# A decoder trunk's differential heads: their norm from sums with tokens on partitions, a reciprocal of eight columns, and a spread by a product with diagonals

## The chip, the cores and the metric

The kernel runs on one core of a Trainium2 chip. The metric is the device time of one execution in microseconds (us), the median of several runs.

## What is computed

Two layers of a decoder trunk over 256 tokens with 1024 features. A layer has a token mixer with three branches (latent attention with 8 heads, differential attention with 4 heads, a convolution module), merged by gates, and a gated MLP. The change touches one statement, the norm of the differential heads' output:

```python
o_b = causal_block_attention(qd, kd, vd, 1.0 / math.sqrt(DIFF_HD), lambda p: p[:, :, 0] - lam * p[:, :, 1])
o_b = rms_norm(o_b, diff_subln_g) * (1.0 - lambda_init)
y_b = o_b.transpose(0, 2, 1, 3).reshape(bsz, s, DIFF_HEADS * DIFF_VD) @ w_out_diff
```

`rms_norm` divides each token's 128 features of one head by the root of the mean of their squares (plus 1e-6) and multiplies by a gain per feature.

## The kernel before, in words

**Tiling.** Activations lie with features on the 128 partitions and tokens along the free dimension. Every weight is streamed once through four slots in chunks of up to 128x2048 (1 MB). A chunk goes four ways: SP loads it into `raw`; ScalarE copies it to `wH` (`high`, L661), which keeps the upper bits; VectorE subtracts to get the rest, `wL` (`low`, L915); TensorE multiplies three times, upper by upper, upper by lower and lower by upper (`blocks`, L1368 to L1370, or L1391 to L1393). SP reloads a slot when TensorE has finished with the chunk four before.

**Order.** The order is written out by hand: each engine runs through the chunks n of a layer in a loop over the two layers. In step n ScalarE and VectorE first split chunk n + 2 and then do what tables such as `SCORES_AT`, `TRANSPOSE_AT`, `VALUES_AT`, `TAPS_AT` and `STATS_AT` put into that step, while TensorE multiplies chunk n (`chunk`), then does `attention`, then `statistic`, then products for the modulation rows (`ada_at`, L1310), most of which run in the first layer only. In the mixer chunks 13 to 32 come in groups of five for two latent heads: queries (n = 13, 18, 23, 28), a gate, keys and values (n = 15, 20, 25, 30; 128x512, TensorE's products of 128 columns L1564 to L1566), and two gates. TensorE needs 48 products for a gate chunk and 18 for a query chunk. VectorE also does the 31 taps of the depthwise convolution, six or eight instructions a step (`taps`, L1002), until step 26.

**The norm before.** The four heads' outputs stand in `oB` and their squares in `oBq` (ScalarE, L746 and L747). Two heads at a time, in chunk 17 and in chunk 22:

- TensorE multiplies the squares by a 128x128 matrix of ones (L1416): `ST`, one bank of PSUM, then holds the sum of each token and head, the same in all 128 partitions, for 512 columns (two heads of 256 tokens).
- ScalarE takes the root into `rdev` (L762, after loading its table).
- VectorE, one step later (18, 23), inverts the 512 columns (L1060) and scales the heads by gain and reciprocal into `oBq` (L1061, semaphore `sub_y`).
- ScalarE makes the upper part `oBH` in step 19 or 24 (L773), VectorE the lower part `oBL` in step 20 or 25 (L1066). Both are needed by the output product, from chunk 33 on.

The bank `ST` and the tile `rdev` serve in turn all the uses in `ST_USES`; the semaphores `st_full` and `st_read` count them, so a use added to the list shifts the counts of those behind it.

Of the kernel before, what the change touches and what calls it, by code (L numbers as in the profile page):

```python
# [29 lines left out]
ALU = mybir.AluOpType  # L30
ACT = mybir.ActivationFunctionType
AX = mybir.AxisListType

P = 128
# [24 lines left out]
LAT = 0  # L59
# [20 lines left out]
TR_USES = ["Rq0", "Rk0", "TD0", "Rq1", "TD1", "Rk1", "TD2", "TD3", "TM0A", "TM0B", "TM1A", "TM1B", "TM2A", "TM2B",  # L80
           "TM3A", "TM3B"]
OB_USES = ["V0", "PD0", "V1", "PD1", "PD2", "PD3", "PM0", "PM1", "PM2", "PM3"]
ST_USES = ["N1", "LAT", "SUB0", "SUB1", "LNS", "LNQ", "N2"]
SC_USES = ["D0", "D1", "D2", "D3", "M0", "M1", "M2", "M3"]

ROPED = ["Rq0", "Rk0", "Rq1", "Rk1", "RM0", "RM1", "RM2", "RM3"]
# [5 lines left out]
VALUES_AT = {9: "PD0", 11: "PD1", 14: "PD2", 16: "PD3", 21: "PM0", 26: "PM1", 31: "PM2", 35: "PM3"}  # L92
ROTATE_AT = {4: ["Rq0"], 5: ["Rk0"], 7: ["Rkr"], 9: ["Rq1"], 10: ["Rk1"], 15: ["RM0"], 20: ["RM1"], 25: ["RM2"],
             30: ["RM3"]}
STATS_AT = {3: "LAT", 17: "SUB0", 22: "SUB1", 27: "LNS", 29: "LNQ"}

TAPS_AT = {8 + i: (0, 1 + 30 * i // 9, 1 + 30 * (i + 1) // 9) for i in range(9)}
TAPS_AT.update({17 + i: (1, 1 + 3 * i, 4 + 3 * i) for i in range(10)})
# [95 lines left out]
FREE = 1  # L194
# [37 lines left out]
class Chain:  # L232
# [5 lines left out]
    def link(self, ins, behind=0):  # L238

        ins.then_inc(self.sem, 1)  # L240
        self.n += 1
        self.eng.wait_ge(self.sem, self.base + self.n - behind)


def trunk_kernel(nc, x, c, positions, ada_w, ada_b, norm1_g, w_in, q_norm_g, w_uq, kv_norm_g, w_ukv, w_out_mla,
# [3 lines left out]
    with stack:  # L249
        def sb(name, shape, dt=F32, where=stack):  # L250
            return where.enter_context(nc.sbuf_tensor(name, shape, dt))
# [4 lines left out]
        def sem(name):  # L256
            return stack.enter_context(nc.semaphore(name))
# [20 lines left out]
        ones = sb("ones", [P, P])  # L278
        eps = sb("eps", [P, 1])
# [9 lines left out]
        sub_g = sb("sub_g", [P, 1])  # L289
# [5 lines left out]
        rdev = sb("rdev", [P, 512])  # L295
        ident = cst[:, C_ID:C_ID + P]

        nmax = sb("nmax", [P, 4])
        esum = sb("esum", [P, 4])
        rsum = sb("rsum", [P, 4])  # L300
        first = ExitStack()
        rows = sb("rows", [P, 9, P], F32, first)
        lam_in = sb("lam_in", [P, LAYERS, 4, HD], F32, first)
# [39 lines left out]
        oB = buf[:, CT:CT + HEADS_D, :]  # L343
        ln_th = buf[:, CT:2 * CT, :]
        oBq = latq[:, 0:HEADS_D, :]
# [16 lines left out]
        sums = [ups[:, i:i + 2, :, :].rearrange("p a k t -> p (a k t)") for i in (0, 2)]  # L362
# [11 lines left out]
        ST = bank("ST")  # L374
# [12 lines left out]
        st_full, st_read = sem("st_full"), sem("st_read")  # L387
# [10 lines left out]
        x_ready, sq_ready, xn_ready, h_hi, h_lo = sem("x_ready"), sem("sq_ready"), sem("xn_ready"), sem("h_hi"), sem("h_lo")  # L398
        lat_y, lat_hi, lat_lo = sem("lat_y"), sem("lat_hi"), sem("lat_lo")
        roped, nb_ready, w_ready = sem("roped"), sem("nb_ready"), sem("w_ready")  # L400
        o_hi, sub_y, sub_hi, sub_lo = sem("o_hi"), sem("sub_y"), sem("sub_hi"), sem("sub_lo")
        conv_done, cen_ready, cen_sq, ln_y, ln_t, ln_u, ln_hi, ln_lo = (
            sem(n) for n in ("conv_done", "centred", "centred_sq", "ln_y", "ln_t", "ln_u", "ln_hi", "ln_lo"))
        m_ready, m_hi, m_lo = sem("merged"), sem("merged_hi"), sem("merged_lo")
# [198 lines left out]
        def _(act):  # L603
# [31 lines left out]
            def squares(l, which):  # L635

                for k in range(DT):
                    if which == 0:
                        act.wait_ge(x_ready, l * DT + k + 1)
                    elif k % 2 == 0:  # L640
# [14 lines left out]
                           scale=-1.0).then_inc(s_table, 1)  # L655
# [40 lines left out]
            def mixer_step(l, n):  # L696
# [58 lines left out]
                if use == "LAT":  # L755
                    st_done(l, use)
                    act.activation(rdev[:, 0:T], ST[:, 0:T], ACT.Sqrt, bias=eps[:, :], scale=1.0 / QR)
                    act.activation(rdev[:, T:2 * T], ST[:, T:2 * T], ACT.Sqrt, bias=eps[:, :],
                                   scale=1.0 / KVR).then_inc(st_read, 1)
                elif use in ("SUB0", "SUB1"):  # L760
                    st_done(l, use)
                    act.activation(rdev[:, :], ST[:, :], ACT.Sqrt, bias=eps[:, :], scale=1.0 / P).then_inc(st_read, 1)  # L762
                elif use == "LNQ":
                    st_done(l, use)
                    act.activation(rdev[:, 0:T], ST[:, 0:T], ACT.Sqrt, bias=eps[:, :], scale=1.0 / CONV_CH).then_inc(st_read, 1)
                if n == 5:
                    act.wait_ge(lat_y, l + 1)
                    act.activation(latH[:, :, :].rearrange("p k t -> p (k t)"), lat[:, :, :].rearrange("p k t -> p (k t)"),
                                   ACT.Copy).then_inc(lat_hi, 1)
                if n in (19, 24):  # L770
                    i = (19, 24).index(n)
                    act.wait_ge(sub_y, l * 2 + i + 1)
                    act.activation(oBH[:, 2 * i:2 * i + 2, :].rearrange("p k t -> p (k t)"),  # L773
                                   oBq[:, 2 * i:2 * i + 2, :].rearrange("p k t -> p (k t)"), ACT.Copy).then_inc(sub_hi, 1)
                if n == 28:
# [91 lines left out]
        def _(dve):  # L867
# [50 lines left out]
            def flat(t):  # L918
                return t.rearrange("p k t -> p (k t)")

            def norm(l, which):

                dve.wait_ge(st_read, FREE + l * len(ST_USES) + (1, 7)[which])
                link(dve.reciprocal(rdev[:, 0:T], rdev[:, 0:T]))
                for k in range(DT + 2):
                    if k < DT:
                        dve.scalar_tensor_tensor(xn[:, k, :], xT[:, k, :], gs[:, which, k:k + 1], rdev[:, 0:T], ALU.mult,
                                                 ALU.mult).then_inc(xn_ready, 1)
                    if k >= 2:
                        j = k - 2  # L930
                        dve.wait_ge(h_hi, l * 2 * DT + which * DT + j + 1)
                        dve.scalar_tensor_tensor(hL[:, j, :], xn[:, j, :], mod[:, 3 * which * DT + j:3 * which * DT + j + 1],  # L932
                                                 hH[:, j, :].bitcast(F32), ALU.add, ALU.subtract).then_inc(h_lo, 1)
# [76 lines left out]
            def mixer_step(l, n):  # L1010
# [45 lines left out]
                if n in (18, 23):  # L1056

                    i = (18, 23).index(n)
                    dve.wait_ge(st_read, FREE + l * len(ST_USES) + 3 + i)
                    link(dve.reciprocal(rdev[:, :], rdev[:, :]))  # L1060
                    dve.scalar_tensor_tensor(flat(oBq[:, 2 * i:2 * i + 2, :]), flat(oB[:, 2 * i:2 * i + 2, :]), sub_g[:, :],  # L1061
                                             rdev[:, :], ALU.mult, ALU.mult).then_inc(sub_y, 1)
                if n in (20, 25):
                    i = (20, 25).index(n)
                    dve.wait_ge(sub_hi, l * 2 + i + 1)
                    dve.tensor_tensor(flat(oBL[:, 2 * i:2 * i + 2, :]), flat(oBq[:, 2 * i:2 * i + 2, :]),  # L1066
                                      flat(oBH[:, 2 * i:2 * i + 2, :]).bitcast(F32), ALU.subtract).then_inc(sub_lo, 1)
                if n in TAPS_AT:
                    taps(*TAPS_AT[n])
                if n == 27:  # L1070

                    dve.wait_ge(st_full, l * len(ST_USES) + 5)
                    dve.tensor_scalar(rdev[:, 0:T], ST[:, 0:T], -1.0 / CONV_CH, None, ALU.mult).then_inc(st_read, 1)
                    dve.wait_ge(st_read, FREE + l * len(ST_USES) + 5)
                    dve.wait_ge(conv_done, l + 1)
                    for k in range(0, CT, 2):
                        ins = dve.tensor_tensor(cv[:, k:k + 2, :], cv[:, k:k + 2, :],
                                                rdev[:, 0:T].unsqueeze(1).broadcast_to([P, 2, T]), ALU.add)
                    ins.then_inc(cen_ready, 1)
                if n == 30:  # L1080
                    dve.wait_ge(st_read, FREE + l * len(ST_USES) + 6)
                    link(dve.reciprocal(rdev[:, 0:T], rdev[:, 0:T]))
                    for t in range(CT):
                        ins = dve.scalar_tensor_tensor(latq[:, t, :], cv[:, t, :], vec[:, V_LNG + t:V_LNG + t + 1],
                                                       rdev[:, 0:T], ALU.mult, ALU.mult)
                    ins.then_inc(ln_y, 1)
# [194 lines left out]
        def _(pe):  # L1281
            def after(s, count):
                pe.wait_ge(s, count)
# [77 lines left out]
            def free(l, s, uses, use):  # L1361
                after(s, FREE + l * len(uses) + uses.index(use))
# [35 lines left out]
            def statistic(l, use):  # L1398

                if use == "LAT":  # L1400
                    for u in range(3):
                        after(pb_read[u % 2], FREE + l * (PB_USES // 2) + u // 2 + 1)
                    sums = [(latq[:, 0:QT, :], QT, 0), (latq[:, QT:QT + KVT, :], KVT, T)]
                elif use in ("SUB0", "SUB1"):
                    i = int(use[3])
                    after(ob_read, FREE + l * len(OB_USES) + OB_USES.index(("PD1", "PD3")[i]) + 1)
                    sums = None
                elif use == "LNS":
                    after(conv_done, l + 1)
                    sums = [(cv[:, :, :], CT, 0)]  # L1410
                else:
                    after(cen_sq, l + 1)
                    sums = [(latq[:, 0:CT, :], CT, 0)]
                free(l, st_read, ST_USES, use)
                if sums is None:
                    pe.matmul(ST[:, :], ones[:, :], oBq[:, 2 * i:2 * i + 2, :].rearrange("p k t -> p (k t)"), start=True,  # L1416
                              stop=True).then_inc(st_full, 1)
                    return
                for src, kt, at in sums:
                    for k in range(kt):  # L1420
                        ins = pe.matmul(ST[:, at:at + T], ones[:, :], src[:, k, :], start=(k == 0), stop=(k == kt - 1))  # L1421
                ins.then_inc(st_full, 1)
# [256 lines left out]
```

## Time and profile before

| | |
|---|---|
| median of 3 runs | 1023.75 us (1021.88 to 1024.07) |
| the profiled execution | 1024.04 us, of which the span of its instructions is 1022.2 us |
| TensorE (PE) | 969.3 us busy, 95% |
| VectorE (DVE) | 765.0 us busy, 75% |
| ScalarE (ACT) | 519.4 us busy, 51% |
| loads and stores | 202.23 MB, mean 198 GB/s |

Engines appear as PE (products), PEld (TensorE's weight loads, which overlap products), DVE, ACT, POOL and SP. L1060 is line 1060 of the kernel. In a line of the timeline stand the start, the duration, the engine, the line, the operation with what it writes and reads, and in brackets the idle time before it and what ended that. The ends of products are modelled, and a product of two 32-bit operands that aren't of the reduced kind appears as two records.

### The profile page before, as it was taken

Reading aid. Unit: us, or ns where it says so; the run is one execution under the profiler, and the core shown is the slowest. Engines: PE = TensorE matmul, PEld = TensorE weight load, DVE = VectorE, ACT = ScalarE, POOL = GpSimd, SP = SyncE. Lnnn points to the kernel's source line nnn. Section 1 sums busy time; section 2 is a strip of 40 time slices with the busy share of each in tenths; the row PEclk is TensorE's granted clock in tenths of the full one; section 3 lists DMA queues with packets and bytes.
Section 4 is the critical chain, followed back from the end, with each engine's and each line's share of the span. In section 5 each row is a group of like instructions: output and inputs, shape, how many; then the busy total and the mean of one; then the engine's idle time right before and its main releaser. Section 6 shows DMA issues by size and latency. Waiting matters only on the chain.

```text
span 1022.2 us, 20227 instructions
## 1 busy us (share of the span) xinstructions
PE 969.3 (95%) x7745; PEld 910.1 (89%) x7745; DVE 765.0 (75%) x1129; ACT 519.4 (51%) x724; POOL 18.1 (2%) x23
## 2 busy tenths in 40 slices
PE   3699999999999999999998999999999999999997
PEld 2498899889888999999988999988988899999997
DVE  2448889995585787889876698999659578888634
ACT  2555345647444555654245554565743465555432
POOL 5000000000000000000000000000000000000001
PEclk9799999999999999999999999999999999999999
DMA  8865545546694455956993544334669535555551
GB/s 305 305 195 177 173 157 177 189 152 218 230 354 147 162 169 167 347 188 240 375 361 90 164 140 134 118 118 132 226 231 360 173 128 187 181 165 170 197 170 42
DMA packets 138951, 202.23 MB, mean 198 GB/s; under 512 B 3416, under 2 KB 114148, under 8 KB 138852
## 3 DMA queue, kind: packets, MB, share of 16 engines
q1 hardware_dynamic: 138501, 200.68, 58.6%
q8 instruction: 65, 1.06, 0.4%
q14 instruction: 34, 0.28, 0.1%
q10 hardware_dynamic: 351, 0.21, 0.1%
HBM read 199.83 MB, written 1.05 MB: 197 GB/s over the span
## 4 chain that ended last, share of the span: by engine, by line
PE 70%; DVE 15%; issue 9%; DMA 2%; SPq 2%; ACT 2%; DVEq 1%; ACTq 0%
PE PB L1368 15%; PE PB L1370 14%; PE PB L1369 14%; DVE wL L915 5%; DVE buf L1002 3%; PE SC L1368 2%; PE SC L1370 2%; PE SC L1369 2%; DMA raw<-in_w_in 2%; DVE ups L1177 1%; DVE rdev L1060 1%; PE PB L1391 1%; PE ST L1421 1%; PE MI L1310 1%; PE TR L1370 1%
## 5 line engine op out<-in xcount | busy, mean ns | idle before, releaser
L1368 PE MATMUL PB<-hH,wH 128*128 128x256 f32 x1376 | 395.8, 288 | 9.5 <-DVE wL L915 9.4
L915 DVE TENSOR_TENSOR wL<-raw,wH 128x2048 fp32r<-128x2048 f32 (+3 forms) x152 | 323.1, 2127 | 92.0 <-ACT wH L661 89.8
L1369 PE MATMUL PB<-hL,wH 128*128 128x256 f32 x1376 | 389.2, 283 | 0.0
L1370 PE MATMUL PB<-hH,wL 128*128 128x256 f32 x1376 | 389.2, 283 | 0.0
L661 ACT ACTIVATE wH<-raw 128x2048 fp32r<-128x2048 f32 (+3 forms) x152 | 268.3, 1782 | 129.5 <-DMA raw<-in_w_down 58.3
L1368 PEld LDWEIGHTS PB<-hH,wH 128*128 128x128 f32 x1376 | 263.7, 192 | 20.4 <-issue 11.1
L1369 PEld LDWEIGHTS PB<-hL,wH 128*128 128x128 f32 x1376 | 263.9, 192 | 0.8 <-issue 0.7
L1370 PEld LDWEIGHTS PB<-hH,wL 128*128 128x128 f32 x1376 | 263.7, 192 | 0.0
L1177 DVE SCALAR_TENSOR_TENSOR ups<-PB,vec,ups 128x254 f32<-128x254 f32 (+1 forms) x176 | 72.9, 476 | 48.8 <-ACT ups L807 48.5
L1002 DVE SCALAR_TENSOR_TENSOR buf<-G,vec,buf 128x256 f32<-128x256 f32 x240 | 98.2, 480 | 0.3
L807 ACT ACTIVATE ups<-PB,vec 128x256 f32<-128x256 f32 x88 | 44.9, 561 | 56.5 <-PE PB L1370 41.5
L1391 PE MATMUL PB<-hH,wH 128*128 128x256 f32 x192 | 57.2, 298 | 17.0 <-DVE hL L932 14.1
L1391 PEld LDWEIGHTS PB<-hH,wH 128*128 128x128 f32 x192 | 38.2, 199 | 20.5 <-DVE hL L932 13.9
L1392 PE MATMUL PB<-hL,wH 128*128 128x256 f32 x192 | 55.7, 290 | 0.0
L1393 PE MATMUL PB<-hH,wL 128*128 128x256 f32 x192 | 55.6, 290 | 0.0
L1368 PE MATMUL SC<-gH,wH 128*128 128x256 f32 x176 | 50.2, 285 | 0.1
L1370 PE MATMUL SC<-gH,wL 128*128 128x256 f32 x176 | 49.8, 283 | 0.0
L1369 PE MATMUL SC<-gL,wH 128*128 128x256 f32 x176 | 49.8, 283 | 0.0
L738 ACT ACTIVATE G<-PB 128x512 f32<-128x512 f32 x24 | 14.4, 598 | 58.1 <-PE PB L1370 58.1
L815 ACT ACTIVATE gH<-ups 128x512 f32 (+1 forms) x22 | 13.9, 633 | 57.5 <-DVE ups L1184 57.5
L1392 PEld LDWEIGHTS PB<-hL,wH 128*128 128x128 f32 x192 | 38.3, 199 | 0.0
L1393 PEld LDWEIGHTS PB<-hH,wL 128*128 128x128 f32 x192 | 38.2, 199 | 0.0
(261 smaller groups left out, 1645.5 us busy)
## 6 DMA issues: line engine op xcount, KB each, us to landing
raw<-in_w_in SPq DMA_DIRECT2D x48, 1024.0 KB, 5.4
raw<-in_w_up SPq DMA_DIRECT2D x44, 1024.0 KB, 5.1
ada<-in_ada_w SPq DMA_DIRECT2D x40, 1024.0 KB, 8.4
raw<-in_w_down SPq DMA_DIRECT2D x22, 1024.0 KB, 4.9
ada_pre<-in_ada_w SPq DMA_DIRECT2D x8, 1024.0 KB, 11.6
raw<-in_w_o SPq DMA_DIRECT2D x8, 1024.0 KB, 8.2
raw<-in_w_out_diff SPq DMA_DIRECT2D x4, 1024.0 KB, 5.4
raw<-in_w_out_conv SPq DMA_DIRECT2D x4, 1024.0 KB, 6.9
```

What stands on the lines that cost most here:

```text
L661: act.activation(wH[s][:, 0:size], raw[s][:, 0:size], ACT.Copy).then_inc(w_hi, 1)
L738: act.activation(G[:, 2 * g:2 * g + 2, :].rearrange("p k t -> p (k t)"), b[:, :], ACT.Tanh, scale=0.5).then_inc(pb_read[u % 2], 1)
L807: ins = act.activation(dst[:, t, :], pb[:, t * T:(t + 1) * T], ACT.Identity, bias=vec[:, bass.ds(V_FB + col + 4 * r, 1)], scale=vec[:, bas ...
L915: dve.tensor_tensor(wL[s][:, 0:size], raw[s][:, 0:size], wH[s][:, 0:size].bitcast(F32), ALU.subtract).then_inc(w_lo[s], 1)
L1002: ins = dve.scalar_tensor_tensor(cv[:, t, :], up_pad[:, t, k:k + T], vec[:, V_CW + k * CT + t:V_CW + k * CT + t + 1], cv[:, t, :], ALU.mul ...
L1177: ins = dve.scalar_tensor_tensor(dst[:, t, lag:], pb[:, t * T:(t + 1) * T - lag], tap(k, t), dst[:, t, lag:], ALU.mult, ALU.add)
L1368: pe.matmul(out, a, xh(k), start=first and k == 0, stop=False, skip_group_check=True)
L1369: pe.matmul(out, a, xl(k), start=False, stop=False, skip_group_check=True)
L1370: ins = pe.matmul(out, b, xh(k), start=False, stop=last and k == kt - 1, skip_group_check=True)
L1391: pe.matmul(out, a, xh(k), start=k == 0 and t == 0, stop=False, skip_group_check=True)
L1392: pe.matmul(out, a, xl(k), start=False, stop=False, skip_group_check=True)
L1393: ins = pe.matmul(out, b, xh(k), start=False, stop=k == kt - 1, skip_group_check=True)
```

## The change

The sums are now taken with tokens on partitions: for each of the two heads and each half of the tokens the squares are the stationary operand and two columns of ones the moving one, four products that leave eight columns in `ST`. ScalarE takes the root of these eight columns into a new tile `rtok`. VectorE, in the step where it inverted 512 columns, inverts eight and multiplies the identity by the roots' inverses, which gives four 128x128 diagonals in `rdev` (new semaphore `sub_diag`). Two chunks after the sums (a chunk after the diagonals' step), in chunk 19 or 24, TensorE multiplies the diagonals by the matrix of ones, which puts each token's reciprocal into all partitions of `ST` again (new uses `SPREAD0`, `SPREAD1`). The scaling on VectorE moves from step 18 to 20 (23 to 25) and reads the reciprocals from `ST`; the upper part on ScalarE moves from step 19 to 21 (24 to 26); the lower part on VectorE from step 20 to 22 (25 to 27). Counts of `st_full` and `st_read` shift by the two new uses (left out below).

```diff
-ST_USES = ["N1", "LAT", "SUB0", "SUB1", "LNS", "LNQ", "N2"]
+ST_USES = ["N1", "LAT", "SUB0", "SPREAD0", "SUB1", "SPREAD1", "LNS", "LNQ", "N2"]
-STATS_AT = {3: "LAT", 17: "SUB0", 22: "SUB1", 27: "LNS", 29: "LNQ"}
+STATS_AT = {3: "LAT", 17: "SUB0", 19: "SPREAD0", 22: "SUB1", 24: "SPREAD1", 27: "LNS", 29: "LNQ"}
+        rtok = sb("rtok", [P, 8])
...
                 elif use in ("SUB0", "SUB1"):
                     st_done(l, use)
-                    act.activation(rdev[:, :], ST[:, :], ACT.Sqrt, bias=eps[:, :], scale=1.0 / P).then_inc(st_read, 1)
+                    act.activation(rtok[:, :], ST[:, 0:8], ACT.Sqrt, bias=eps[:, :], scale=1.0 / P).then_inc(st_read, 1)
...
-                if n in (19, 24):
-                    i = (19, 24).index(n)
-                    act.wait_ge(sub_y, l * 2 + i + 1)
+                if n in (21, 26):
+                    i = (21, 26).index(n)
+                    act.wait_ge(st_read, FREE + l * len(ST_USES) + 4 + 2 * i)
                     act.activation(oBH[:, 2 * i:2 * i + 2, :].rearrange("p k t -> p (k t)"),
                                    oBq[:, 2 * i:2 * i + 2, :].rearrange("p k t -> p (k t)"), ACT.Copy).then_inc(sub_hi, 1)
...
                 if n in (18, 23):
 
                     i = (18, 23).index(n)
-                    dve.wait_ge(st_read, FREE + l * len(ST_USES) + 3 + i)
-                    link(dve.reciprocal(rdev[:, :], rdev[:, :]))
-                    dve.scalar_tensor_tensor(flat(oBq[:, 2 * i:2 * i + 2, :]), flat(oB[:, 2 * i:2 * i + 2, :]), sub_g[:, :],
-                                             rdev[:, :], ALU.mult, ALU.mult).then_inc(sub_y, 1)
+                    dve.wait_ge(st_read, FREE + l * len(ST_USES) + 3 + 2 * i)
+                    link(dve.reciprocal(rtok[:, :], rtok[:, :]))
+                    dve.tensor_tensor(rdev[:, :].rearrange("p (j t) -> p j t", j=4),
+                                      ident.unsqueeze(1).broadcast_to([P, 4, P]),
+                                      rtok[:, 0:8:2].unsqueeze(2).broadcast_to([P, 4, P]), ALU.mult).then_inc(sub_diag, 1)
                 if n in (20, 25):
                     i = (20, 25).index(n)
+                    dve.wait_ge(st_full, l * len(ST_USES) + 4 + 2 * i)
+                    dve.scalar_tensor_tensor(flat(oBq[:, 2 * i:2 * i + 2, :]), flat(oB[:, 2 * i:2 * i + 2, :]), sub_g[:, :],
+                                             ST[:, :], ALU.mult, ALU.mult).then_inc(st_read, 1)
+                if n in (22, 27):
+                    i = (22, 27).index(n)
                     dve.wait_ge(sub_hi, l * 2 + i + 1)
                     dve.tensor_tensor(flat(oBL[:, 2 * i:2 * i + 2, :]), flat(oBq[:, 2 * i:2 * i + 2, :]),
                                       flat(oBH[:, 2 * i:2 * i + 2, :]).bitcast(F32), ALU.subtract).then_inc(sub_lo, 1)
...
                     after(ob_read, FREE + l * len(OB_USES) + OB_USES.index(("PD1", "PD3")[i]) + 1)
-                    sums = None
+                    free(l, st_read, ST_USES, use)
+                    for j in range(4):
+                        h, a = 2 * i + j // 2, j % 2
+                        ins = pe.matmul(ST[:, 2 * j:2 * j + 2], oBq[:, h, a * P:(a + 1) * P], ones[:, 0:2], start=True,
+                                        stop=True, skip_group_check=True)
+                    ins.then_inc(st_full, 1)
+                    return
+                elif use in ("SPREAD0", "SPREAD1"):
+                    after(sub_diag, l * 2 + int(use[6]) + 1)
+                    free(l, st_read, ST_USES, use)
+                    pe.matmul(ST[:, :], ones[:, :], rdev[:, :], start=True, stop=True).then_inc(st_full, 1)
+                    return
...
-                if sums is None:
-                    pe.matmul(ST[:, :], ones[:, :], oBq[:, 2 * i:2 * i + 2, :].rearrange("p k t -> p (k t)"), start=True,
-                              stop=True).then_inc(st_full, 1)
-                    return
```

## Rows read from the trace of the kernel before

**Rows 1.** The page, part 1: busy time of each engine, its share, instructions.

```profile
PE 969.3 (95%) x7745; PEld 910.1 (89%) x7745; DVE 765.0 (75%) x1129; ACT 519.4 (51%) x724; POOL 18.1 (2%) x23
```

**Rows 2.** The page, part 4: the chain that ended last, share of the span by line.

```profile
PE PB L1368 15%; PE PB L1370 14%; PE PB L1369 14%; DVE wL L915 5%; DVE buf L1002 3%; PE SC L1368 2%; PE SC L1370 2%; PE SC L1369 2%; DMA raw<-in_w_in 2%; DVE ups L1177 1%; DVE rdev L1060 1%; PE PB L1391 1%; PE ST L1421 1%; PE MI L1310 1%; PE TR L1370 1%
```

**Rows 3.** TensorE's waits, 620 to 830 us: total, times, longest (us).

```profile
PE PB L1368 <- DVE wL L915: 4.7, 3, 2.3
```

**Rows 4.** Timeline of TensorE around chunks 21, 26 (both layers) and 31 (second).

```profile
181.15 0.28 PE L1566 MATMUL PB<-wL,latH 128*128 128x128 f32 x1
182.50 0.38 PE L1368 MATMUL PB<-hH,wH 128*128 128x256 f32 x1 [1.07 <-DVE wL L915]
...
209.13 0.28 PE L1566 MATMUL PB<-wL,latH 128*128 128x128 f32 x1
210.37 0.39 PE L1368 MATMUL PB<-hH,wH 128*128 128x256 f32 x1 [0.97 <-DVE wL L915]
...
669.99 0.28 PE L1566 MATMUL PB<-wL,latH 128*128 128x128 f32 x1
672.52 0.38 PE L1368 MATMUL PB<-hH,wH 128*128 128x256 f32 x1 [2.25 <-DVE wL L915]
...
697.96 0.28 PE L1566 MATMUL PB<-wL,latH 128*128 128x128 f32 x1
700.39 0.39 PE L1368 MATMUL PB<-hH,wH 128*128 128x256 f32 x1 [2.16 <-DVE wL L915]
...
728.44 0.28 PE L1566 MATMUL PB<-wL,latH 128*128 128x128 f32 x1
728.55 0.33 PE L1368 MATMUL PB<-hH,wH 128*128 128x256 f32 x1
```

**Rows 5.** Timeline of VectorE, second layer, steps 18, 19, 21 and 22.

```profile
663.67 3.35 DVE L1060 RECIPROCAL rdev<-rdev 128x512 f32<-128x512 f32 x1
667.06 0.75 DVE L1061 SCALAR_TENSOR_TENSOR latq<-buf,sub_g,rdev 128x512 f32<-128x512 f32 x1
667.73 2.46 DVE L1002 SCALAR_TENSOR_TENSOR buf<-G,vec,buf 128x256 f32<-128x256 f32 x6
670.11 2.29 DVE L915 TENSOR_TENSOR wL<-raw,wH 128x2048 fp32r<-128x2048 f32 x1
...
681.88 1.15 DVE L974 TENSOR_REDUCE nmax<-SC 128x1 f32<-128x128 f32 x4
...
685.31 2.29 DVE L915 TENSOR_TENSOR wL<-raw,wH 128x2048 fp32r<-128x2048 f32 x1
```

**Rows 6.** VectorE's groups by line: busy us, mean ns, idle before.

```profile
L1108 DVE SCALAR_TENSOR_TENSOR xn<-G,PB 128x512 f32<-128x512 f32 x16 | 10.9, 684 | 3.3 <-PE PB L1370 2.8
L953 DVE TENSOR_TENSOR qD<-qraw,cos 128x512 f32<-128x512 f32 x8 | 5.5, 684 | 0.0
L983 DVE RECIPROCAL rsum<-esum 128x4 f32<-128x4 f32 x16 | 2.8, 175 | 0.0
```

**Rows 7.** Timeline of TensorE: the sums in chunk 17, and four two-column products.

```profile
658.56 0.28 PE L1370 MATMUL PB<-hH,wL 128*128 128x256 f32 x1
658.68 1.02 PE L1416 MATMUL ST<-latq,ones 128*128 128x512 f32 x2
659.14 0.68 PE L1368 MATMUL PB<-latH,wH 128*128 128x256 f32 x1
659.65 0.28 PE L1369 MATMUL PB<-latL,wH 128*128 128x256 f32 x1
...
303.38 0.28 PE L1393 MATMUL PB<-hH,wL 128*128 128x256 f32 x1
303.50 0.95 PE L1328 MATMUL MI<-halves,ada_rows 128*128 128x2 f32 x8
304.31 0.36 PE L1368 MATMUL PB<-hH,wH 128*128 128x256 f32 x1
304.52 0.28 PE L1369 MATMUL PB<-hL,wH 128*128 128x256 f32 x1
```

**Rows 8.** Timeline of ScalarE, second layer: the split copies for chunks 21 and 24.

```profile
664.45 1.92 ACT L661 ACTIVATE wH<-raw 128x2048 fp32r<-128x2048 f32 x1 [1.58 <-DMA raw<-in_w_in]
...
679.65 1.91 ACT L661 ACTIVATE wH<-raw 128x2048 fp32r<-128x2048 f32 x1
```

More of the change, by code:

```diff
@@ L400, in trunk_kernel @@
         roped, nb_ready, w_ready = sem("roped"), sem("nb_ready"), sem("w_ready")
-        o_hi, sub_y, sub_hi, sub_lo = sem("o_hi"), sem("sub_y"), sem("sub_hi"), sem("sub_lo")
+        sub_diag = sem("sub_diag")
+        o_hi, sub_hi, sub_lo = sem("o_hi"), sem("sub_hi"), sem("sub_lo")
         conv_done, cen_ready, cen_sq, ln_y, ln_t, ln_u, ln_hi, ln_lo = (
@@ L921, in norm @@
             def norm(l, which):
-                dve.wait_ge(st_read, FREE + l * len(ST_USES) + (1, 7)[which])
+                dve.wait_ge(st_read, FREE + l * len(ST_USES) + (1, 9)[which])
                 link(dve.reciprocal(rdev[:, 0:T], rdev[:, 0:T]))
@@ L1070, in mixer_step @@
                 if n == 27:
-                    dve.wait_ge(st_full, l * len(ST_USES) + 5)
+                    dve.wait_ge(st_full, l * len(ST_USES) + 7)
                     dve.tensor_scalar(rdev[:, 0:T], ST[:, 0:T], -1.0 / CONV_CH, None, ALU.mult).then_inc(st_read, 1)
-                    dve.wait_ge(st_read, FREE + l * len(ST_USES) + 5)
+                    dve.wait_ge(st_read, FREE + l * len(ST_USES) + 7)
                     dve.wait_ge(conv_done, l + 1)
@@ L1080, in mixer_step @@
                 if n == 30:
-                    dve.wait_ge(st_read, FREE + l * len(ST_USES) + 6)
+                    dve.wait_ge(st_read, FREE + l * len(ST_USES) + 8)
                     link(dve.reciprocal(rdev[:, 0:T], rdev[:, 0:T]))
```

## The prediction

> **What bounds the kernel now.** I read the page first: TensorE is busy for 95% of the span and VectorE for 75% [rows 1], so time is to be had only where TensorE waits. The share of the chain by line comes next [rows 2]: VectorE's reciprocal L1060, four instructions in the whole program, holds 1% of the span by itself. So in some stretch the chain runs through VectorE, and the line that the change removes lies on it. It would be wrong to book those four times 3.35 us as the gain: a piece on the chain is worth only the wait that it causes on the engine that is full otherwise. The list of TensorE's waits shows how much that is: between 620 and 830 us (the second layer) it waits three times, 4.7 us, for VectorE's weight splits L915 [rows 3].
>
> The timeline of TensorE says where [rows 4]. In each layer the first product of chunk 21 and of chunk 26 waits for L915. The idle column gives 1.07 and 0.97 us in the first layer, 2.25 and 2.16 us in the second. That column understates it: it counts from the end that is modelled for the product before, 0.28 us after its start, while such products follow each other every 0.11 us. I count from start to start. Blocked, the step from the last product of chunk 20 or 25 to the next chunk takes 1.35, 1.24, 2.53 and 2.43 us; the same step without a wait, at chunk 30 to 31, takes 0.11 us. TensorE loses 1.24 + 1.13 + 2.42 + 2.32 = 7.1 us. The first layer loses less because there TensorE has further work of its own in chunks 18 and 23 (the modulation rows).
>
> Why VectorE is late stands in its timeline [rows 5]: it is never idle here. In step 18 the reciprocal at 663.67 and the scaling at 667.06 come between the split for chunk 20 and six taps, and the split that chunk 21 waits for starts only at 670.11.
>
> **The change, part by part.** Worked at the first wait of the second layer; there are four such places.
>
> *Removed and moved on VectorE.* Step 18 loses the reciprocal of 512 columns (3.35 us) and the scaling (0.75 us). It gains a reciprocal of 8 columns; L983 with 4 columns takes 0.175 us and 512 columns take 3.35 [rows 5, 6], so 0.2 us. It gains a product of the identity with eight roots, both operands spread by a stride of zero. The trace shows no such operand pair. The nearest row is L953, 128x512 with one operand spread, 0.68 us [rows 6], which I take. From below it can't gain; from above I allow the 3.35 us of the reciprocal, the slowest 512 columns here. So step 18 shrinks from 6.4 us to about 3.2 us: 663.67 + 0.2 + 0.7 = 664.6, six taps (2.4 from start to start) to 667.0, split of chunk 21 (2.29) to 669.3. The scaling comes back in step 20, reading PSUM; L1108 reads PSUM at 128x512 in 0.68 us against 0.75 for L1061 [rows 5, 6], so no extra. The low half moves from step 20 to 22. In all VectorE does 2.5 us less in five steps.
>
> *Added on TensorE.* The sum over channels was one product with 512 moving columns, two records. From the product before it to the second product after it lie 1.09 us; less two regular steps of 0.12 that is 0.85 us [rows 7]. The spread has the same form and so costs 0.85 us. The sums with tokens on partitions are four products with 128x128 weights and two columns. Their form is there, in L1328 (four products, eight records): 1.14 us less 0.24, so 0.90 us [rows 7]. Net per use: 0.90 + 0.85 - 0.85 = 0.90 us, four uses 3.6 us, none of it hidden, as TensorE is full in these chunks.
>
> The Trainium skill, "TensorE: Matmul & The Clock Gate", section "Back-to-back issue gap", puts an isolated product of up to 64 columns at about 60 cycles, 25 ns. By that the eight records would take an estimated 0.2 us where L1328 takes 0.90, and the sum would be some 2.8 us lower; the measured row decides.
>
> *ScalarE.* The root covers 8 columns instead of 512 (less, counted as nothing: the split copy behind it waits for its transfer anyway, 1.58 us [rows 8]). The high half moves from step 19 to 21, behind the value product's copy and ahead of the split copy for chunk 24, which therefore moves back by some 0.6 us from 679.65 to 680.3 and ends at 682.2; VectorE wants it at 685.31 [rows 5, 8], or 2.5 us sooner once it is ahead, 682.8. So that is covered, by 0.6 us; without that cover the split waits by what is lacking.
>
> *New waits.* The spread waits for the diagonals, ready at about 664.6. TensorE gets there after chunks 18 and 19, 18 + 48 products of 0.12 us behind 659.65 [rows 7], so after 667.5: 3 us of cover. If it went, chunk 20 and all behind it on TensorE would stand. The scaling in step 20 waits for the spread; VectorE reaches it past 674, some 5 us after it; behind it stand taps and the split for chunk 23. The high half on ScalarE waits for the scaling; behind it stands the split copy named above. The queues of SP and POOL get and lose nothing; each weight load keeps its chunk.
>
> *Sum.* TensorE is ready for chunk 21 at 669.99 + 0.11 + 0.90 = 671.0 and the split ends at 669.3: the wait is gone with 1.7 us to spare, and with the product at 3.35 us it would be 0.9 us. At chunk 26 VectorE starts from the row maxima, which then wait for the scores: these end 1.5 us sooner than now, and now VectorE starts its maxima at 681.88 with no idle time before them, so it can start by 680.4 [rows 5]. From there to the end of the split for chunk 26 took 18.4 us (to 700.3, just before TensorE's 700.39 [rows 4]), less 2.5: 696.3. TensorE wants it at 697.96 + 0.11 - 1.5 + 0.90 = 697.5. Spare: 1.2 us. In the first layer TensorE arrives a microsecond later still, for its own work. So all 7.1 us fall away and 3.6 come in: -3.5 us. What follows (the convolution's norm, the output products, the up and down stage) hangs on TensorE's progress and moves with it. The profiled execution lasted 1024.04 us, 1022.2 of it span; it becomes 1020.5. The median of the runs lies 0.3 us under the profiled one, at 1023.75, so I say 1020.3.
>
> **The rivals.**
>
> *The second waits stay.* VectorE's lead is lost while its row maxima wait for the scores, and chunk 26 is late as before. For it: the spare is 1.2 us, worked from several rows. Against it: two microseconds of VectorE's work are truly gone between the maxima and that split. It decides if VectorE loses more than 1.2 us there. In full it gives back 1.13 + 2.32 = 3.45 us: 1023.7; in part, 1022 to 1023.7, no change.
>
> *Slower: the transfer of chunk 21 (and 26), and not VectorE's queue, sets the split.* ScalarE waited 1.58 us for this chunk before its copy at 664.45, which ended at 666.37 [rows 8]. If the copy ended later than 671.0 - 2.3 = 668.7, the wait would come back; at 670 all of it, and the 3.6 us added on TensorE stand alone: 1023.75 + 3.6 = 1027.4. Against it: the load is released by chunk 17, which ends no later than now, so the copy should keep its 2.3 us of margin.
>
> *The sums cost nothing.* If the eight weight loads hid behind the chunk before, a use would cost 0.85 less: up to 3.4 us further, 1016.9. Against it is L1328's 0.90 us. The rule named above points this way.
>
> *It does not do what it says* can be put aside: a reciprocal's time follows its columns in these rows (0.175 and 3.35 us).
>
> **How the numbers follow.** Forecast 0.70, second waits 0.17, transfer 0.09, cheap sums 0.04. The forecast's own spread: 0.9 us less if the uses cost 0.65 each, up to 1.3 more if a wait remains in part or the new product is slow: 1019.4 to 1021.6. The range reaches on to the middle of the second case and half a microsecond down for the run's own scatter (three runs from 1021.88 to 1024.07): 1018.9 to 1023.0. A measurement can tell about 0.2%, 2 us, from no change: the line for faster is 1021.7. Faster takes nearly all of the forecast and the cheap sums, 0.67; the rest of the forecast and most of the second case make 0.23 for the same; the transfer and a little scatter make 0.10 for slower.
>
> **What would show it.** Right: no wait for L915 at chunks 21 and 26 in either layer; the reciprocal at about 0.2 us and the product at about 0.7; four products with two columns ahead of each root, and a 512-column product two chunks later, together 1.75 us per use on TensorE; the second layer shorter by some 3 us, the first by half a microsecond. Wrong: a wait at the spread for VectorE, or at chunk 26 for L915 behind row maxima that wait for scores, or a copy for chunk 21 that ends past 668.7; then the gain is less by what the idle column shows there.

## The result: faster by 0.7%, twice what was forecast

The changed kernel took 1016.65 us (median of 5 runs, 1014.66 to 1019.22) beside 1024.07 us for the kernel before in the same comparison (5 runs, 1021.88 to 1025.41). The ratio is 0.9931, with an interval of 0.9912 to 0.9950: 7 us less, where the prediction said 3.5. The time lies below the predicted range. Everything that the prediction said about the norm itself came true. The rest of the gain comes from a line of the diff that it had not priced. (Here and below a difference in us is worked out from the ratio, unless two times are set beside each other; the medians alone give somewhat other ones.)

The profiled execution of the changed kernel is the slowest of its five (1019.22 us, span 1017.3). Its own busy times, as in [rows 1]:

```profile
PE 970.3 (95%) x7777; PEld 911.7 (90%) x7777; DVE 755.4 (74%) x1133; ACT 518.5 (51%) x724; POOL 18.0 (2%) x23
```

VectorE lost 9.6 us and TensorE gained one. TensorE's waits between 620 and 830 us, to compare with [rows 3] (total, times, longest):

```profile
PE PB L1399 <- DVE hL L1128: 1.4, 1, 1.4
PE TR L1472 <- DVE W L992: 1.3, 1, 1.3
PE PB L1399 <- DVE hL L934: 0.6, 1, 0.6
PE PB L1376 <- DVE xn L1116: 0.5, 1, 0.5
```

The line of the weight splits (L915, now L917), 4.7 us before, is gone; the others were there before. VectorE's timeline says why, at the same place as [rows 5] (at this place the execution of the changed kernel runs 0.1 us behind that of before: what it had gained until then, a stretch at a lower clock took back, as told below):

```profile
663.78 0.20 DVE L1062 RECIPROCAL rtok<-rtok 128x8 f32<-128x8 f32 x1
664.01 0.69 DVE L1063 TENSOR_TENSOR rdev<-cst,rtok 128x512 f32<-128x512 f32 x1
664.62 2.46 DVE L1004 SCALAR_TENSOR_TENSOR buf<-G,vec,buf 128x256 f32<-128x256 f32 x6
666.99 2.29 DVE L917 TENSOR_TENSOR wL<-raw,wH 128x2048 fp32r<-128x2048 f32 x1
...
674.49 0.75 DVE L1069 SCALAR_TENSOR_TENSOR latq<-buf,sub_g,ST 128x512 f32<-128x512 f32 x1
...
679.57 0.62 DVE L976 TENSOR_REDUCE nmax<-SC 128x1 f32<-128x128 f32 x2 [0.75 <-PE SC L1501]
...
693.14 2.28 DVE L917 TENSOR_TENSOR wL<-raw,wH 128x2048 fp32r<-128x2048 f32 x1
```

The reciprocal takes 0.20 us for 3.35, the product with the diagonals 0.69 (0.7 was taken, up to 3.35 allowed), and the split for chunk 21 starts 3.1 us earlier. TensorE's timeline holds the other side: first the four sums in the first layer, then the spread, then the step from chunk 20 to chunk 21 in the first and in the second layer:

```profile
169.66 0.28 PE L1378 MATMUL PB<-hH,wL 128*128 128x256 f32 x1
169.78 0.95 PE L1418 MATMUL ST<-ones,latq 128*128 128x2 f32 x8
170.59 0.36 PE L1376 MATMUL PB<-latH,wH 128*128 128x256 f32 x1
170.79 0.28 PE L1377 MATMUL PB<-latL,wH 128*128 128x256 f32 x1
...
180.38 1.02 PE L1425 MATMUL ST<-rdev,ones 128*128 128x512 f32 x2
180.84 0.68 PE L1376 MATMUL PB<-latH,wH 128*128 128x256 f32 x1
181.36 0.28 PE L1377 MATMUL PB<-latL,wH 128*128 128x256 f32 x1
...
183.12 0.27 PE L1581 MATMUL PB<-wL,latH 128*128 128x128 f32 x1
183.24 0.33 PE L1376 MATMUL PB<-hH,wH 128*128 128x256 f32 x1
...
670.93 0.27 PE L1581 MATMUL PB<-wL,latH 128*128 128x128 f32 x1
671.04 0.33 PE L1376 MATMUL PB<-hH,wH 128*128 128x256 f32 x1
```

From 169.66 to 170.79 are 1.13 us, less two regular steps of 0.12: the eight records cost 0.89 us (0.90 was forecast). The spread, 180.38 to 181.36 less one step, costs 0.86 (0.85). Chunk 21 now follows 0.12 and 0.11 us behind the product before it, where it took 1.35 and 2.53 [rows 4].

So far nothing explains 7 us. For that I laid the starts of the same instructions of both kernels beside each other. A difference that changes between two of them was made between them. The columns are the start in the kernel before, and how much later (+) or earlier (-) each other kernel's profiled execution reaches it; the last two columns are experiments, below.

| start of | before | after | only the shift (e1) | no shift (e8) |
|---|---|---|---|---|
| layer 0, first copy into `G` (L711, 64x256) | 67.03 | +1.12 | -0.57 | -0.04 |
| layer 0, last gate rows (L740) | 256.10 | +0.28 | -0.63 | -0.76 |
| layer 0, first eviction of the up stage (L809) | 336.07 | -0.49 | -1.44 | -0.77 |
| layer 0, first product of the down stage | 461.32 | -0.52 | -1.41 | -0.78 |
| layer 0, last product of the down stage | 530.20 | -1.56 | -2.97 | -0.79 |
| layer 1, first copy into `G` | 560.65 | -1.44 | -4.37 | -3.91 |
| layer 1, last gate rows | 744.01 | -3.09 | -4.36 | -5.48 |
| layer 1, first eviction of the up stage | 824.00 | -3.88 | -5.12 | -5.51 |
| layer 1, first product of the down stage | 949.27 | -3.91 | -5.12 | -5.54 |
| layer 1, last product of the down stage | 1012.82 | -4.98 | -6.18 | -5.55 |

(The lines are those of the changed kernel.) In the column "after" the mixers, where the change was made, give -0.84 and -1.65. But the way from the last gate rows to the up stage, which holds the output products and has no statement of the change, gives -0.8 in each layer, and the down stages give another -1.04 and -1.07.

Two differences in this column belong to the execution and not to the kernel: +1.1 us at the start, before any of the change has run, and 1.5 us in the second mixer. With both goes TensorE's granted clock, which has two levels, 1.00 (2.4 GHz) and 0.50 (1.2 GHz). At the start it is 0.50 from 50.5 to 52.5 us in the changed kernel's execution and 1.00 in that of before. The table of windows shows the second mixer; its columns are the window, its length, each engine's busy time with its instructions, the granted clock (a mean over the window), the DMA share and GB/s. Changed kernel:

```profile
640.00:645.00 5.00, 3.69 (x27) 3.55 (x26) 4.93 (x12) 4.35 (x8) 0.00 (x0) 0.83 0.61 166
645.00:651.00 6.00, 6.00 (x45) 6.00 (x44) 5.96 (x11) 0.27 (x1) 0.00 (x0) 0.86 0.31 106
```

Kernel before:

```profile
640.00:645.00 5.00, 3.74 (x32) 3.54 (x31) 4.93 (x11) 4.08 (x7) 0.00 (x0) 1.00 0.33 86
645.00:651.00 6.00, 6.00 (x52) 5.97 (x51) 5.96 (x11) 1.28 (x3) 0.00 (x0) 1.00 0.54 173
```

In 640 to 651 us the granted clock is 0.83 and 0.86 after, 1.00 before, and the difference goes from -1.46 to +0.10 between the gate rows on either side of it. TensorE had waited 1.3 us for `W` (L992) just ahead, but it waits so before as well. Without these 1.5 us the second mixer gave -3.2.

### The profile page after: what moved, and what is told of

Its sections match the earlier page's. It is cut to its first block, busy times and chain, and to the rows that moved or that the text cites. A ratio compares the mean times of both kernels' runs of the same rounds, so it can differ in the third digit from the quotient of the medians.

```text
span 1017.3 us, 20309 instructions
## 1 busy us (share of the span) xinstructions
PE 970.3 (95%) x7777; PEld 911.7 (90%) x7777; DVE 755.4 (74%) x1133; ACT 518.5 (51%) x724; POOL 18.0 (2%) x23
## 3 DMA queue, kind: packets, MB, share of 16 engines
q8 instruction: 65, 1.06, 0.5%
HBM read 199.83 MB, written 1.05 MB: 197 GB/s over the span
## 4 chain that ended last, share of the span: by engine, by line
PE 79%; DVE 10%; issue 5%; DMA 2%; SPq 2%; ACT 2%; DVEq 0%; ACTq 0%
PE PB L1376 18%; PE PB L1378 17%; PE PB L1377 17%; DVE wL L917 4%; PE SC L1376 2%; DMA raw<-in_w_in 2%; PE SC L1378 2%; PE SC L1377 2%; DVE ups L1185 1%; PE PB L1399 1%; PE MI L1318 1%; PE ST L1436 1%; PE PB L1400 1%; PE PB L1401 1%; PE SC L1499 1%
## 5 line engine op out<-in xcount | busy, mean ns | idle before, releaser
L917 DVE TENSOR_TENSOR wL<-raw,wH 128x2048 fp32r<-128x2048 f32 (+3 forms) x152 | 322.9, 2125 | 93.8 <-ACT wH L663 92.1
L1376 PEld LDWEIGHTS PB<-hH,wH 128*128 128x128 f32 x1376 | 264.5, 192 | 13.6 <-issue 7.0
L809 ACT ACTIVATE ups<-PB,vec 128x256 f32<-128x256 f32 x88 | 44.9, 560 | 56.5 <-PE PB L1378 41.8
L740 ACT ACTIVATE G<-PB 128x512 f32<-128x512 f32 x24 | 14.3, 597 | 58.3 <-PE PB L1378 58.3
```

The lines of the kernel that those rows point to most:

```text
L740: act.activation(G[:, 2 * g:2 * g + 2, :].rearrange("p k t -> p (k t)"), b[:, :], ACT.Tanh, scale=0.5).then_inc(pb_read[u % 2], 1)
L809: ins = act.activation(dst[:, t, :], pb[:, t * T:(t + 1) * T], ACT.Identity, bias=vec[:, bass.ds(V_FB + col + 4 * r, 1)], scale=vec[:, bas ...
L917: dve.tensor_tensor(wL[s][:, 0:size], raw[s][:, 0:size], wH[s][:, 0:size].bitcast(F32), ALU.subtract).then_inc(w_lo[s], 1)
L1376: pe.matmul(out, a, xh(k), start=first and k == 0, stop=False, skip_group_check=True)
```

## The experiments

**First group.** What in the change speeds up products that it doesn't touch? The new tile `rtok` (8 floats, 32 bytes per partition) stands in the list of tiles ahead of the operands of the output and down products (`oBH` to `uL`, `gH`, `gL`) and of `latH` and `latL`, and pushes them 32 bytes further from the weights' slots. `hH` and `hL` stand ahead of the weights and are not moved. The rival: VectorE's relief does it. Four kernels tell them apart: the shift alone, another shift, the relief alone, and a shift of `hH` and `hL` too.

*e1, the shift alone, without the change:*

```diff
         rsum = sb("rsum", [P, 4])
+        pad = sb("pad", [P, 8])
```

> The kernel before with one unused tile of 32 bytes per partition where the change has its tile of roots; nothing else changes. Address theory: every tile allocated behind it (the moving operands of the output, down and latent products, oBH to uL, gH, gL, latH, latL) now starts 32 bytes past a multiple of 64 while the weights stay at a multiple of 64, and their products follow each other every 117 to 118 ns instead of 119.9: 576 x 2.8 + 1056 x 2.2 + 192 x 2.3 ns = 4.4 us at most, some of it under waits, so 3.5 to 4.4 us faster than before, about 1020.0; the waits for the splits of chunks 21 and 26 stay. Rival (the shorter pitch follows from the change's new timing of VectorE and ScalarE): 1024, the same as before.

Measured: 1021.59 us beside 1023.28, ratio 0.9974 (0.9956 to 0.9991): 2.7 us less, with 0.9 to 4.5 by the interval. The waits for the split stay:

```profile
PE PB L1369 <- DVE wL L916: 9.6, 16, 2.3
```

In the table above its mixers give -0.06 and nothing, its output stages -0.8 each, its down stages -1.56 and -1.06: just where the changed kernel had its surplus. (The first down stage gains half a microsecond more than in the changed kernel, as its products run on a lower level there; see the last section. The further -1.40 between the layers is VectorE's, as shown at e8.) A tile that nothing reads or writes makes the kernel faster.

*e2, the change with 64 bytes in place of 32 in all:*

```diff
         rtok = sb("rtok", [P, 8])
+        pad = sb("pad", [P, 8])
```

> The changed kernel with 32 further unused bytes behind the tile of roots, so that all tiles behind it start at multiples of 64 as before the change. Address theory: the pitch of the output and down products is 119.9 ns again, and what is left is the prediction's own sum, 7.1 us of waits less 3.6 us of products: 3.5 us faster than before, 1020.5, and 3.5 to 4 us slower than the changed kernel. Rival (new timing): 1016.7 like the changed kernel.

Measured: 1014.44 us, ratio 0.9905 (0.9883 to 0.9927). The form in which I held the theory, that a distance of a multiple of 64 bytes is the slow one, fell: at 64 bytes the moved operands are as fast as at 32 or faster. A neutral place had still to be found.

*e3, the kernel before without the inversion:*

```diff
-V_LINKS, V_LINKS_UP = 239, 14
+V_LINKS, V_LINKS_UP = 237, 14
...
                     dve.wait_ge(st_read, FREE + l * len(ST_USES) + 3 + i)
-                    link(dve.reciprocal(rdev[:, :], rdev[:, :]))
```

> The kernel before without the reciprocal of 512 columns (its inversion is left out, so the heads are multiplied by the root); no tile moves and no product is added. If the waits of chunks 21 and 26 hung on VectorE's 3.35 us, all four are gone and nothing is added on TensorE: 7.1 us faster than before, about 1017. If the splits wait for their transfers, or the second waits return behind the row maxima: 3.5 us or less.

Measured: 1015.75 us, ratio 0.9917 (0.9895 to 0.9938): 8.5 us less. All the waits for the split in the whole run: here, in the kernel before, and in the changed kernel:

```profile
PE PB L1367 <- DVE wL L915: 2.8, 12, 0.2
PE PB L1368 <- DVE wL L915: 9.4, 16, 2.3
PE PB L1376 <- DVE wL L917: 2.8, 12, 0.2
```

So the four long waits hang on the reciprocal. Its interval (6.3 to 10.7 us) holds the 7.1 us of the prediction. In its trace, against that of before, the stretches between gate rows around the four places are shorter by 1.28, 1.18, 2.46 and 2.38 us, 7.3 in all. The output and down stages show nothing here: the relief does not touch those.

*e4, `hH` and `hL` moved as well, in the changed kernel:*

```diff
+        pad_h = sb("pad_h", [P, 8])
         hH = sb("hH", [P, DT, T], F32R)
         hL = sb("hL", [P, DT, T], F32R)
+        pad_w = sb("pad_w", [P, 8])
```

> The changed kernel with 32 unused bytes ahead of hH and hL and 32 behind them, so that these two moving operands also start 32 bytes past a multiple of 64, and weights and all other tiles keep their places modulo 64. Address theory: the 4704 products with hH or hL as moving operand also go at about 117.1 instead of 119.9 ns: 13.2 us less, of which perhaps 9 to 13 reach the end as part of it lies under waits: 1004 to 1008. Rival (it is not the moving operand's place): 1016.7 like the changed kernel.

Measured: 1008.9 us, ratio 0.9854 (0.9831 to 0.9878). In absolute addresses `h` moves by 32 bytes, the weights by 64, the rest by 96; against the weights that is -32 for `h` and +32 for the rest. Now the products of `h`, most of the kernel, are faster too, at 118.3 ns rather than the 117.1 expected, and the time lies a little above the expected range.

**Second group.** Is it the distance to the weights, or the operand's own address? And what does the change do by itself, where nothing is shifted?

*e5, the kernel before with the weights 64 bytes further on (behind them 960 bytes, so that the rest moves by 1024):*

```diff
+        pad_w = sb("pad_w", [P, 16])
         loaded = ExitStack()
...
         wH = [sb(f"wH{i}", [P, SLOT], F32R) for i in range(RAW)]
+        pad_after = sb("pad_after", [P, 240])
```

> The kernel before with 64 unused bytes ahead of the weight slots (wL, wH) and 960 behind them: the weights start 64 bytes further on, every other tile keeps its address modulo 1024. If the pitch of a product hangs on where its moving operand lies relative to its weights, all of them speed up: from 119.9 ns to about 116 to 118, for hH and hL too, some 4700 x 2 to 3 ns + 1800 x 3 ns = 14 to 20 us of product time and 10 to 17 us of the whole. If it hangs on the moving operand's own address, nothing changes: 119.9 ns and the time of before.

Measured: 1004.63 us beside 1024.39, ratio 0.9819 (0.9794 to 0.9844): 18.5 us, with nothing of the change in it, and more than the 10 to 17 expected. `hH` and `hL` are where they always were; only the weights moved, and what stands behind them by 1024 bytes, which by e8 below makes no difference. And now VectorE is later for TensorE than before:

```profile
PE PB L1370 <- DVE wL L917: 13.6, 19, 3.0
```

*e6, the kernel before with every tile 64 bytes further on:*

```diff
+        pad = sb("pad", [P, 16])
         xT = sb("xT", [P, DT, T])
```

> The kernel before with 64 unused bytes ahead of the first tile, so that every tile moves by the same 64 bytes. Relative theory: 119.9 ns everywhere and the time of before. Own-address theory: 116 ns for the output and down products and 118 or less for hH and hL, 10 us faster or more.

Measured: 1025.13 us, ratio 1.0011 (0.9995 to 1.0027). No difference: for these 64 bytes it is the distance that counts and not the address.

*e7, the change with the weights moved as in e5* (`pad_w` 16, `pad_after` 232, the other 8 being `rtok`):

> The changed kernel with the weights 64 bytes further on and all operands that move at the addresses of before modulo 1024. Relative theory: the gain of the weights' shift on the kernel before, and the change's own 3.5 us on top: some 14 to 20 us faster than before, 1004 to 1010. Own-address theory: 1020.5, the change's own part alone.

Measured: 994.3 us (993.63 to 995.98), ratio 0.9708 (0.9689 to 0.9727). This is the fastest of all: 30 us below the kernel before, where 14 to 20 were expected, and its ratio lies 0.022 below the change's own. Against e5, measured beside it, the change is worth 1.1%, 10 to 11 us, and the wait falls from 13.6 us to

```profile
PE PB L1378 <- DVE wL L919: 7.4, 17, 0.6
```

That is more than the 3.5 us of the prediction's sum. In the traces it lies at the four places: between the gate rows around them e7 is 10.9 us shorter than e5. In e5 the long waits there go with the lower clock: it is 0.50 from 179.25 to 182.25, from 657.0 to 663.5 and from 687.75 to 690.75 us, where TensorE waits 1.85, 3.04 and 1.80 us for L917 up to 179.25, 657.86 and 687.38; in e7 it is 1.00 from 175 to 190 and from 650 to 695 us. The runs do not separate what the waits and what the clock have of the 10.9.

*e8, the change without a shift that matters* (1024 bytes in all):

```diff
         rtok = sb("rtok", [P, 8])
+        pad = sb("pad", [P, 248])
```

> The changed kernel with 992 unused bytes behind the 32 of the tile of roots: all tiles behind it keep their address modulo 1024 (the run with 64 bytes in all kept it modulo 64 only, and its output and down products still went at 116 ns). Either address theory: 119.9 ns everywhere, and what is left is the sum of the prediction, 3.5 us faster than before. If a good part of the change's gain has another cause than waits and addresses: 6 us or more.

Measured: 1018.52 us, ratio 0.9954 (0.9936 to 0.9972): 4.7 us less, 2.9 to 6.6 by the interval. Its column in the table has no gain in the output stages or the down stages. It gains 3.1 us from the last product of the first down stage to the second layer, and this is not the change. VectorE's idle time ahead of the copy that fetches the next layer's vectors is 2.0 us shorter than before; before, then e8:

```profile
536.97 0.36 DVE L1206 COPY vec<-vec_all 128x384 f32 x1 [3.38 <-issue]
534.21 0.36 DVE L1215 COPY vec<-vec_all 128x384 f32 x1 [1.40 <-issue]
```

The profile names no cause for it ("issue"); it is 3.44 us in the changed kernel, 1.99 in e1, 2.27 in e3. The other 1.1 us lie behind the first product of the second layer and go with the clock of that execution: 1.00 from 525 to 545 us, where the executions of before and after have 0.92 and 0.91. (e1 has 0.91 too, and its 1.40 us there are all VectorE's.) e8 gives 1.5 us back in the second mixer, where its clock is 0.66 from 640 to 645 us; that is why the table has only -1.57 there. Between the gate rows around the four places it gains 0.44, 0.34, 1.60 and 1.53 us, 3.9 in all; the changed kernel 0.44, 0.33, 1.61 and 1.54. Beside e3, which has the waits away and nothing added, it stands 0.0037 higher, 3.8 us, for the 3.6 us of added products; in the traces it is 7.3 less 3.9, 3.4 us.

**Third group.** How long is the pattern? *e9 and e10* are e7 with the weights 128 and 96 bytes further on (`pad_w` 32 and 24, `pad_after` 216 and 224).

> The changed kernel with the weights 128 bytes further on (64 in the run before), operands that move at the addresses of before modulo 1024. Relative place theory, with a pattern that repeats every 256 bytes (0 and 256 bytes apart went at 119.9 ns, 64 at 113.6 to 116.6): if the pitch falls further toward the middle of the pattern, 108 to 113 ns and 975 to 990 us; if it repeats every 128 bytes, 119.9 ns again and 1018 to 1020.

> The same with 96 bytes. Pattern of 256 bytes: between the runs with 64 and 128, 110 to 115 ns. Pattern of 128 bytes: like 32 bytes on the other side, 117 to 118 ns, 1005 to 1010 us.

Measured: 1014.23 us, ratio 0.9889 (0.9869 to 0.9909), and 1011.44 us, 0.9864 (0.9837 to 0.9892), beside 1025.32. Both lie well above e7. The pattern of 256 bytes is out, as the step (below) does not fall further toward 128; a pattern of 128 bytes fits better, though e9 is faster than its 1018 to 1020 and e10 a little slower than its 1005 to 1010.

**The pitch.** What changes is how soon one product follows another. For that I take the step from start to start between neighbouring 128x256 products (single records, steps under 0.135 us) and sort by the moving operand. Mean in ns, and how many bytes the operand lies further from the weights than before (modulo 128, whole multiples of 128 named):

| kernel | h in the mixer | h in the up stage | output products | down stage (g) |
|---|---|---|---|---|
| before | 119.89 (0) | 119.91 (0) | 119.88 (0) | 119.96 (0) |
| e6, all moved | 119.86 (0) | 119.89 (0) | 119.89 (0) | 119.95 (0) |
| e8 | 119.84 (0) | 119.92 (0) | 119.86 (1024) | 119.99 (1024) |
| e9 | 118.83 (-128) | 118.67 (-128) | 118.58 (896) | 118.84 (896) |
| after | 119.88 (0) | 119.90 (0) | 117.11 (32) | 117.80 (32) |
| e1 | 119.87 (0) | 119.90 (0) | 117.09 (32) | 117.29 (32) |
| e10 | 118.19 (32) | 118.14 (32) | 117.77 (32) | 117.90 (32) |
| e4 | 118.31 (96) | 118.31 (96) | 116.72 (32) | 116.68 (32) |
| e2 | 119.88 (0) | 119.95 (0) | 116.37 (64) | 115.76 (64) |
| e5 | 114.42 (64) | 115.70 (64) | 113.53 (64) | 114.58 (64) |
| e7 | 114.61 (64) | 113.61 (64) | 114.31 (64) | 116.61 (64) |

Only operands whose distance changed have another step (by more than 0.2 ns). In the timeline of TensorE it looks like this: first and last of the 48 products of one chunk of the down stage. Before, second layer, 5.64 us for 47 steps:

```profile
961.10 0.28 PE L1368 MATMUL SC<-gH,wH 128*128 128x256 f32 x1
...
966.74 0.28 PE L1370 MATMUL OB<-gH,wL 128*128 128x256 f32 x1
```

After, the same chunk, 5.54 us:

```profile
957.08 0.28 PE L1376 MATMUL SC<-gH,wH 128*128 128x256 f32 x1
...
962.62 0.28 PE L1378 MATMUL OB<-gH,wL 128*128 128x256 f32 x1
```

e7, a chunk of the first layer, 5.32 us:

```profile
460.68 0.28 PE L1378 MATMUL SC<-gH,wH 128*128 128x256 f32 x1
...
466.00 0.28 PE L1380 MATMUL OB<-gH,wL 128*128 128x256 f32 x1
```

The duration column says 0.28 in all of them. The ends of products are modelled, so only the starts show it.

## Why the prediction was half right

**Right, with its sizes.** *The waits.* "TensorE loses 1.24 + 1.13 + 2.42 + 2.32 = 7.1 us": e3 takes the reciprocal away and is 8.5 us faster (6.3 to 10.7), 7.3 of it at the four places, and its four waits are gone. *What is added.* 0.90 us per use was forecast: 0.89 for the sums, 0.86 for the spread in the place of 0.85. *VectorE's schedule.* The split for chunk 21 was to end at 669.3 with TensorE ready at 671.0; it ended at 669.28 and TensorE came at 671.04. At chunk 26 the forecast was 696.3 and 697.5; it was 695.42 and 697.39. That these times agree as they stand, and not only against each other, is partly luck: the low clock ahead of them had taken back what the execution had gained before. *The cover of the spread.* The diagonals were ready at 664.70, and TensorE reached the spread at 668.19, 3.5 us later (3 were forecast). *ScalarE.* The high half was to push the split copy for chunk 24 back by 0.6 us. Against the gate rows ahead of it that copy moved from 1.09 to 1.61 us, by 0.52; as TensorE is 1.5 us earlier there, it starts sooner in absolute terms. *The sum.* -3.5 us was forecast, the four places show -3.9, and e8, which is the change in a neutral place, -4.7 (2.9 to 6.6).

**Wrong: the step after the sum.** "What follows (the convolution's norm, the output products, the up and down stage) hangs on TensorE's progress and moves with it." It does hang on it, but a part of it also ran faster by itself. The step that failed is the one that prices the parts: the new tile stands at nothing there, without a reason. The diff's line `rtok = sb("rtok", [P, 8])` moves every tile behind it, and the products that read those tiles came 2% closer together. The size can be worked out: 564 steps of output products by 2.77 ns, 1049 of the down stage by 2.16 and 176 of `lat` products by 2.3 (119.37 to 117.05) make 1.6 + 2.3 + 0.4 = 4.2 us; the stages show -0.8 twice and about -1.05 twice, 3.7. By itself it measured 2.7 (0.9 to 4.5). The product of e1's and e8's ratios, 0.9974 times 0.9954, is 0.9928, and the change measured 0.9931: the two parts together leave nothing over that these runs could tell, about 3 us either way by the intervals.

**The rivals.** *Second waits stay* and *the transfer sets the split* are both out: there is no wait at chunk 26, and the copy for chunk 21 starts at 664.52 and ends at 666.44, with the transfer ending a wait of 1.56 us before it as in [rows 8]. *The sums cost nothing* gave 1016.9, almost the measured time, and is the wrong explanation all the same: the eight records took 0.89 us. The sentence of the Trainium skill ("TensorE: Matmul & The Clock Gate", "Back-to-back issue gap") behind it, on an isolated product, gives an estimated 0.2 us for them; the trace does not agree. Each of these records has a weight load of its own; no run tells whether that is the reason. From the time alone, this rival would have seemed confirmed.

**What stays open.** Why the distance matters: a conflict between the reads of the weights and those of the moving operand is a guess that no run tests. Moving the two halves of the weights (`wL`, `wH`) apart, which could tell which of them matters, was not tried; so it is open too why 64 bytes is better than 32 or 96. Nor can the runs say why the means at 128 (118.6 to 118.8) are not quite the 119.9 of 0 and 1024.

## What to carry to other kernels

A diff that adds a tile also moves every tile behind it. On a kernel bound by TensorE, measure the step between starts of neighbouring products before and after, per moving operand, and try a few paddings between the moving operands and the weights: here 64 bytes gave 18.5 us without any other change. To measure what an edit does by itself, put its new tiles where nothing behind them moves, or pad up to a place whose steps are those of before. And what a removed wait is worth can change with the speed of the full engine: the same change gave 0.46% at the old step and 1.1% with the weights moved, where TensorE waited 13.6 us for the split and not 9.4.

## What the runs showed of the hardware that was not expected

*The step between products depends on the distance of their operands.* 119.9 ns at a distance like that of before, 116.7 to 118.3 at 32 or 96 bytes more, 113.5 to 116.6 at 64 (means of a stage), with all tiles moved together changing nothing.

*At one distance there are two levels.* At 64 bytes a chunk of the down stage runs at 113.2 to 113.7 ns or at 117.7 to 117.9 throughout, and where chunks follow each other without a gap the level stays. In e7 the chunks of the first layer begin on the lower level and nearly all of the second are on the upper; in e2 the first layer is all on the upper and nearly all of the second on the lower, with the operands at the same distances in both layers. The same is seen at other distances: 116.7 and 117.8 ns in e1 and 117.4 and 118.6 in e10 (32 bytes, modulo 128), 118.7 and 120.0 in e9 (128). In the traces of before, e6 and e8 every chunk is at 119.8 to 120.0. So a mean of a stage is a mix of two levels, and small differences between rows of the table need not be differences of distance. The runs do not show what sets the level.

*The clock.* A profiled execution of this kernel has short stretches with the granted clock at 0.50 (1.2 GHz), as from 641.2 to 644.2 us in e8, and their place differs from one execution to the next: in means over windows it is 0.83 and 0.86 from 640 to 651 us after, 0.66 from 640 to 645 in e8, 1.00 there before and in e1. One such stretch cost 1.5 us, so a difference of two single executions is not a measure of a 3 us change; a difference within a stage is a better one, where both executions have the same clock there.
